# GpSimd issues the first tile's first eight v rows within its last u rows, and every later v row four places sooner

### What is the reference?

```python
def one(xb):                                   # PEER for a block of tokens
    ...                                        # idx (token, 8, 16), gates g
    a = jnp.einsum('td,thkd->thk', xb, u_tab[idx], preferred_element_type=jnp.float32)
    wgt = (g * jax.nn.gelu(a, approximate=False)).astype(xb.dtype)
    return jnp.einsum('thk,thkd->td', wgt, v_tab[idx])
```

### What was edited?

GpSimd now issues the v rows in one list over all tiles, with a counter. From position i = 100 of round 0 on (where only u rows were issued before) one v row of tile 0 follows each u row, until eight are out. In every later round position i issues the v rows up to i + 4, so that the first four rows of the next tile follow the last u rows of a round. All waits stand as before within `u_rows` and `v_rows`, and no other engine's program is changed.

```diff
+                v_order = [(t, i) for t in range(TILES) for i in range(NV[t])]
+                AHEAD, FIRST_AT, issued = GP4, 100, 0
                 for t in range(TILES + 1):
                     nu, nv = NU[t] if t <= PT else 0, NV[t - 1] if t else 0
                     for i in range(max(nu, nv)):
                         if t <= PT and i % (P // nu) == 0 and i * nu // P < nu:
                             u_rows(t, i * nu // P)
-                        if i < nv:
-                            v_rows(t - 1, i)
+                        upto = V0[t - 1] + i + 1 + AHEAD if i < nv else (min(RV, max(0, i + 1 - FIRST_AT)) if t == 0 else 0)
+                        while issued < min(upto, len(v_order)):
+                            v_rows(*v_order[issued])
+                            issued += 1
```

### What did one profiled run look like?

How to read it: one execution, slowest core, us unless ns; L and a number is a source line. 1 busy time by engine, 2 the same in 40 slices (tenths; PEclk the granted TensorE clock), 3 DMA queues, 4 the chain that set the end, 5 groups by cost and what they waited for, 6 DMA issues and landing times.

```text
span 4320.4 us, 47441 instructions
## 1 busy us (share of the span) xinstructions
PE 2864.8 (66%) x16977; PEld 1791.7 (41%) x16977; DVE 2477.1 (57%) x5662; ACT 632.6 (15%) x1258; POOL 2418.4 (56%) x2485
## 2 busy tenths in 40 slices
PE   6999888698884767758876676757444455333354
PEld 4767555477774434426544354525111122000010
DVE  3558354213878499957644584675466467567411
ACT  3223343101211134411101011000000000000000
POOL 1000034321554677767667676676776677777675
PEclk8999989798897888979888788878566656665656
DMA  6543499985997999999999999999999999999999
GB/s 248 203 165 127 135 360 364 378 331 200 383 386 277 415 397 369 360 414 421 421 414 420 420 409 407 420 418 419 392 409 399 400 415 413 411 420 420 363 417 355
DMA packets 459142, 1565.22 MB, mean 362 GB/s; under 512 B 50486, under 2 KB 99863, under 8 KB 436860
## 3 DMA queue, kind: packets, MB, share of 16 engines
q0 software_dynamic: 351376, 1271.99, 74.3%
q1 hardware_dynamic: 104652, 269.22, 16.3%
q10 hardware_dynamic: 2880, 20.97, 1.3%
HBM read 1514.97 MB, written 47.14 MB: 362 GB/s over the span
## 4 chain that ended last, share of the span: by engine, by line
POOL 29%; DMA 20%; PE 17%; issue 12%; DVE 9%; POOLq 1%; ACT 1%; SPq 0%; DVEq 0%; ACTq 0%
DMA v_rows<-in_peer_v,expertsT 14%; POOL u_rows L1028 13%; POOL v_rows L1041 12%; PE ps_bank L1225 6%; PE ps_y L1395 5%; POOL v_rows_extra L1041 3%; DVE u_rows L2119 3%; DMA u_rows<-in_peer_u,experts 3%; DMA v_rows<-in_cache_v 2%; PE ps_bank L1231 2%; DMA v_rows_extra<-in_peer_v,expertsT 1%; DVE neg_max L1662 1%; PE ps_y L1353 1%; PE ps_bank L1144 0%; PE ps_y L1331 0%
## 5 line engine op out<-in xcount | busy, mean ns | idle before, releaser
L2119 DVE CUSTOM_DVE_ANT_0 u_rows<-u_rows,h_rows 128x1024 f32<-128x1024 f32 x1056 | 1292.3, 1225 | 1111.5 <-DMA u_rows<-in_peer_u,experts 939.0
L1028 POOL DMA_INDIRECT u_rows<-in_peer_u,experts x1024 | 1086.6, 1061 | 463.0 <-issue 286.6
L1395 PE MATMUL ps_y<-v_rows,w_columns 128*32 128x512 f32 x3552 | 660.6, 880 | 923.5 <-DMA v_rows<-in_peer_v,expertsT 882.4
L1041 POOL DMA_INDIRECT v_rows<-in_peer_v,expertsT x888 | 941.1, 1060 | 493.0 <-PE ps_y L1395 249.0
L1395 PEld LDWEIGHTS ps_y<-v_rows,w_columns 128*32 128x32 f32 x3552 | 133.4, 139 | 1308.2 <-issue 1305.4
L1225 PE MATMUL ps_bank<-weights,turned_a 128*128 128x256 f32 (+1 forms) x2688 | 614.6, 389 | 16.9 <-DVE u_then_b L1763 8.5
L1225 PEld LDWEIGHTS ps_bank<-weights,turned_a 128*128 128x128 f32 (+1 forms) x2688 | 509.0, 191 | 155.6 <-issue 77.3
L1231 PE MATMUL ps_bank<-turned_a,weights 128*128 128x256 f32 (+1 forms) x1280 | 271.4, 372 | 0.9 <-ACT turned_a L1419 0.9
L1395 PE MATMUL ps_y<-v_rows_extra,w_columns 128*32 128x512 f32 x672 | 144.1, 1005 | 188.1 <-DMA v_rows_extra<-in_peer_v,expertsT 187.3
L237 POOL DMA_DIRECT2D w_in_buf<-in_w_in x13 | 11.6, 891 | 440.3 <-DVE w_in_low L416 440.3
L1231 PEld LDWEIGHTS ps_bank<-turned_a,weights 128*128 128x128 f32 x1280 | 233.0, 202 | 59.4 <-issue 33.7
(11 more groups left out here) (288 smaller groups left out, 3547.3 us busy)
## 6 DMA issues: line engine op xcount, KB each, us to landing
u_rows<-in_cache_kT POOLq DMA_DIRECT2D x128, 512.0 KB, 6.4
v_rows<-in_cache_v POOLq DMA_DIRECT2D x128, 512.0 KB, 6.3
weights<-in_w_gates SPq DMA_DIRECT2D x48, 1024.0 KB, 8.3
weights<-in_peer_w_q SPq DMA_DIRECT2D x40, 1024.0 KB, 7.7
w_in_buf<-in_w_in POOLq DMA_DIRECT2D x14, 2048.0 KB, 8.9
weights<-in_w_att_out SPq DMA_DIRECT2D x20, 1024.0 KB, 8.2
weights<-in_w_gm_out SPq DMA_DIRECT2D x20, 1024.0 KB, 8.2
weights<-in_w_out SPq DMA_DIRECT2D x20, 1024.0 KB, 8.2
```

The costliest lines, as they stand in the source:

```text
L1028: pool.indirect_dma_start(ur[:, slot, :], None, g.peer_u, bass.IndirectOffsetOnAxis(ap=col, axis=0)).then_inc(s_ur[slot], 16)
L1041: pool.indirect_dma_start((vx if other else vr)[:, slot, :], None, g.peer_v, bass.IndirectOffsetOnAxis(ap=idxT[:, t % 3, k:k + 1], axis=0) ...
L1395: last = nc.tensor.matmul(ps_y[32 * j:32 * (j + 1), b:b + CB], wcol[:, base:base + 32], (vx if four[j][0] else vr)[:, four[j][1], b:b + CB ...
L2119: nc.vector.tensor_tensor_reduce(ur[:, slot, :], ur[:, slot, :], hrow[:, t % 2, :], 1.0, 0.0, ALU.mult, ALU.add, a[:, s:s + 1]).then_inc(s ...
```

### How fast was the old version?

| | before |
|---|---|
| time, median of 3 runs (lowest to highest) | 4336.41 us (4332.21 to 4340.12) |
| span of the profiled execution | 4320.4 us |
| busy: PE, VectorE, GpSimd, ScalarE | 66%, 57%, 56%, 15% |
| queue of the gathers (q0) | 1271.99 MB, 74.3% of 16 DMA engines' span |
| u_rows gathers | 1024, median 10.1 us from issue to landing |
| v_rows gathers | 888 and 168 into the larger ring, median 9.6 and 9.7 us |
| chain that ended last | POOL 29%, DMA 20%, PE 17%, issue 12%, VectorE 9% |

### What was predicted before the run?

It took the gathers to bound the kernel, with DMA engines full at 421 GB/s, so only holes in this traffic count. The sum 4336 - 4 + 30 = 4362 us gave a forecast of 4360 us, range 4322 to 4395.

### Faster or slower?

Run time went up by 2.6%.

| | before | after |
|---|---|---|
| time, median (lowest to highest) | 4336.0 us (4332.2 to 4340.1) | 4449.9 us (4440.5 to 4458.8) |
| ratio to before, 95% interval | | 1.0264 (1.0246 to 1.0283) |
| span of the profiled execution | 4320.4 us | 4438.8 us |
| gathers and bytes | 1272 MB in the queue of the gathers | the same |

The changed kernel is slower by 114 us. It moves the same bytes with the same 47441 instructions, so the time went mostly into waiting. From the page after: the busy line, the chain that ended last, and four groups (busy and mean ns of one, then the idle time just before them and what ended most of it).

What follows compares the result with a forecast made beforehand.

Steps and rivals of the forecast that it cites:

- The side: Whole kernel: slower by over 0.2%, chance 0.58; within 0.2% had 0.18 and faster by over 0.2% had 0.24.
- The starts of the rounds: Starts of rounds 2 to 6: slot 4's later u row leaves a hole of about 6 us each, 30 us lost in all.
- eight gathers later: Start of a round: the u row of slot 4 is issued eight gathers later, as the last before GpSimd's stop.
- Elsewhere the ring of 8 binds as before: Outside the starts of the rounds: the ring of 8 v buffers limits as before, with no term in the sum.
- The first eight rows: Before round 1: eight v rows are worth 10 us; GpSimd's new stop of some 6 us leaves about 4 us of gain.
- the hole before round 1: Before round 1: DMA share 0.46 while GpSimd waits 14.65 us for tile 1's experts; the change can fill this hole.
- The strongest way to the other side: Queued gathers and weight loads cover the later result in each round, and the first rows' whole 10 us stay: 4324 us.
- Rounds 7 and 8: Starts of rounds 7 and 8: they have the ring of 20 and should have no hole.

### Why was the prediction wrong?

The forecast was 4360 us, in a range up to 4395; the kernel takes 4449.9 us. The side was right, and so was the way in which the starts of the rounds lose time. Two terms of the sum were wrong, one in size and one put at nothing.

**The main cause.** In the order of before the gathers keep the DMA engines full through this part of the kernel: a share of 1.02 at 421 GB/s from 1900 to 2200 us, and 1.01 at 382 GB/s in round 1. GpSimd issues u and v rows in one order, and stops when the ring of eight v buffers is full, until TensorE adds. But before TensorE adds it needs steps of VectorE that stand behind dots of u rows. With v four places ahead, the u rows that it needs are among the last ones issued before the stop. So the queue runs low or empty while VectorE works, TensorE adds, and the next gathers land. At the start of round 3 GpSimd stopped for 18.20 us where it had stopped for 7.68 us, and the DMA share over those 28 us fell from 1.01 to 0.64; in round 1 the share fell from 1.01 to 0.93, and GpSimd's stops grew from 22.9 to 77.3 us. With v only two places ahead the kernel took 4361.8 us: three quarters of the loss were gone.

**The starts of the rounds, forecast at 30 us.** The prediction set the arrival of slot 4's u row against the emptying of the queue; the step was "I count a hole of about 6 us in each of rounds 2 to 6". It was mis-sized: the traces show 10.2, 19.8, 15.1, 13.6 and 6.5 us, 65 us in all. With the order changed only around the starts the kernel lost 78 us, and its trace shows the same 65 us there; and with the result of the tile before taken behind slot 1, three slots sooner, the changed kernel gave back 32 us. In round 3 the hole that was counted is there: from the dot of slot 4 (2272.80 us) to GpSimd's next gather (2279.38 us) went 6.6 us. Left out was the way back to full traffic: the first u row after the stop was issued at 2280.62 us and its dot began at 2285.93 us, 5.3 us later. The Trainium skill (DMA: Bandwidth & Descriptors, section "Anatomy of one DMA — SWDGE (gpsimd) path") gives about 2 us plus the bytes at 436 GB/s for one transfer issued from GpSimd, an estimate of 3.2 us for 512 KB. This trace has 5.3 us, with one gather issued 1.2 us ahead of this one and others behind it, and the term needed the measured time. The weights, behind slot 1, were left out as well: TensorE waited 9.40 us for them, and before the change not at all. That wait ends before the one for the result, so it added nothing by itself; with the result taken early it is what kept GpSimd's stop at 13.30 us. The prediction's "eight gathers later" mixes two counts: the u row of slot 4 goes out four gathers later in the queue, and has none in place of eight behind it when GpSimd stops.

**The inside of the rounds, forecast at nothing.** The step was "Elsewhere the ring of 8 binds as before". It failed: round 1 lost 41.6 us between its positions 32 and 128, and with the order changed only inside the rounds the kernel lost 72 us, 48 us of them in that stretch and most of the rest where it turned from one order to the other. The prediction counted the gathers behind the last v row of a tile, some 17, and their number is the same in both orders. It did not count those behind the u rows that TensorE's other work hangs on. In round 1 the work of attention goes from TensorE to VectorE and ScalarE and back, and the u rows issued and not yet dotted at GpSimd's stops fell from 4.5 in the mean to 1.7; with v two places ahead they were 2.7, and this stretch lost 6.7 us. It was not that VectorE was nearly full: with the dots of round 1 halved, VectorE was busy for 221 of 323 us, and the loss there was still 46.5 us. That the loss follows this count is shown by the two-place run; that it goes by way of the attention work is argued from the trace, and no run took that work away.

**The first eight rows, forecast at a gain of 4 us.** Alone, with every later v row where it was, they gained 7 us (3 to 14 by the interval), so the size was about right. But they did not fill the hole before round 1, whose DMA share was 0.45 where it had been 0.46. And in the changed kernel GpSimd stopped right after them for 11.23 us, behind five u rows, where some 6 us behind four were forecast; what the eight rows are worth beside that stop is not shown. (The strongest way to the other side was priced at 4324 us; its own terms, 4336 less 10, give 4326.)

**Rounds 7 and 8** lose nothing, as forecast: there the ring has 20 buffers, and ahead of the ninth v row of round 7 GpSimd stands still for 0.3 us in both orders.

### What carries over to other kernels?

When one queue issues for two consumers and one ring is what stops it, count for each thing that the freeing engine needs how many transfers lie behind it in the queue when the stop comes; moving one stream ahead takes that number away from the other stream. Do this count inside the loop as well as at its borders, and add to each hole the time from the restart to the first landing. Issuing sooner does not help a stream whose ring is full anyway: here TensorE waited 69 us less for v rows, and the kernel took 114 us more.

### What did the runs show that I had not expected?

- The loss bends: four places ahead cost 114 us, two places 29 us. By the traces it bends inside round 1 (41.6 and 6.7 us), and much less at the starts of the rounds (65 and 34 us).
- Halving the dots in round 1 gained 19.5 us in that stretch even in the order of before (296.0 to 276.5 us), although the DMA share was 1.01 there. With the shorter dots the share was 1.04 and the rate rose from 382 to 407 GB/s, so here a share of 1 did not say that the traffic couldn't be faster. Why the rate rose was not tried.
